# Folded key halves, 64 by 64 score tiles and joined adaLN strips in a two-layer decoder trunk

**Profiler page.** How to read it: one execution, slowest core, us unless ns; L and a number is a source line. 1 busy time by engine, 2 the same in 40 slices (tenths; PEclk the granted TensorE clock), 3 DMA queues, 4 the chain that set the end, 5 groups by cost and what they waited for, 6 DMA issues and landing times.

```text
span 2114.8 us, 36417 instructions
## 1 busy us (share of the span) xinstructions
PE 2064.1 (98%) x15579; PEld 1801.1 (85%) x15579; DVE 921.4 (44%) x1415; ACT 665.7 (31%) x1156; POOL 55.7 (3%) x95
## 2 busy tenths in 40 slices
PE   5999999999999999989999999999999999999998
PEld 2589999999999656669999999999999999985676
DVE  3544736456374322245552525343444435363223
ACT  3224534444353212245222223222222222241221
POOL 0000000000000100000000000000000000001000
PEclk8999999999999999999999999999999999999999
DMA  9972112221211878745222231313232223228522
GB/s 361 397 256 103 62 65 87 76 82 62 81 61 61 309 279 317 302 175 191 81 104 83 76 124 43 134 69 120 83 120 83 100 78 106 83 99 336 214 80 104
DMA packets 57600, 298.44 MB, mean 141 GB/s; under 512 B 6248, under 2 KB 6656, under 8 KB 30256
## 3 DMA queue, kind: packets, MB, share of 16 engines
q1 hardware_dynamic: 47760, 252.33, 32.1%
q0 software_dynamic: 8976, 43.57, 5.9%
q10 hardware_dynamic: 720, 0.36, 0.1%
HBM read 277.19 MB, written 23.11 MB: 142 GB/s over the span
## 4 chain that ended last, share of the span: by engine, by line
PE 96%; DMA 1%; DVE 1%; ACT 1%; issue 0%; DVEq 0%; ACTq 0%
PE PJ L853 57%; PE PJ L1115 15%; PE MX L1045 3%; PE PJ L1137 2%; PE PJ L880 2%; PE MX L974 2%; PE MX L1081 1%; PE MX L983 1%; PE MX L997 1%; PE MX L822 1%; DMA obuf<-in_w_front 1%; PE MX L1284 1%; PE MX L1272 1%; DMA gT<-in_g_T 1%; PE MX L1287 1%; PE MX L1247 0%
## 5 line engine op out<-in xcount | busy, mean ns | idle before, releaser
L853 PE MATMUL PJ<-h_hi,w_hi 128*128 128x272 f32 x3200 | 674.8, 292 | 0.0
L853 PE MATMUL PJ<-h_hi,w_lo 128*128 128x272 f32 x3200 | 662.3, 288 | 0.0
L853 PE MATMUL PJ<-h_lo,w_hi 128*128 128x272 f32 x3200 | 660.0, 288 | 0.0
L853 PEld LDWEIGHTS PJ<-h_hi,w_hi 128*128 128x128 f32 x3200 | 502.6, 188 | 17.1 <-issue 13.7
L853 PEld LDWEIGHTS PJ<-h_lo,w_hi 128*128 128x128 f32 x3200 | 502.6, 188 | 0.0
L853 PEld LDWEIGHTS PJ<-h_hi,w_lo 128*128 128x128 f32 x3200 | 500.0, 189 | 0.0
L1832 DVE TENSOR_TENSOR w_lo<-raw,w_hi 128x2048 fp32r<-128x2048 f32 x94 | 215.4, 2291 | 300.0 <-ACT w_hi L1386 299.6
L1115 PE MATMUL PJ<-w_hi,h_hi 128*128 128x512 f32 x448 | 183.3, 409 | 0.0
L1386 ACT ACTIVATE w_hi<-raw 128x2048 fp32r<-128x2048 f32 x94 | 179.3, 1908 | 9.4 <-PE PJ L880 7.8
L1115 PE MATMUL PJ<-w_hi,h_lo 128*128 128x512 f32 x448 | 176.5, 394 | 0.0
L1115 PE MATMUL PJ<-w_lo,h_hi 128*128 128x512 f32 x448 | 176.2, 393 | 0.0
(11 more groups left out here) (364 smaller groups left out, 2075.1 us busy)
## 6 DMA issues: line engine op xcount, KB each, us to landing
arena<-in_w_ada SPq DMA_DIRECT2D x64, 1024.0 KB, 6.5
raw<-in_w_in_mlstm SPq DMA_DIRECT2D x52, 1024.0 KB, 4.9
raw<-in_w_in_attn SPq DMA_DIRECT2D x36, 1024.0 KB, 4.9
obuf<-in_w_front SPq DMA_DIRECT2D x32, 1024.0 KB, 8.3
raw<-in_w_out_attn SPq DMA_DIRECT2D x16, 1024.0 KB, 8.5
raw<-in_w_out_mlstm SPq DMA_DIRECT2D x16, 1024.0 KB, 4.9
obuf<-in_w_in_mlstm SPq DMA_DIRECT2D x12, 1024.0 KB, 8.4
arena<-in_state_C POOLq DMA_DIRECT2D x8, 1024.0 KB, 6.7
```

The lines of the kernel that those rows point to most:

```text
L853: last = mm(PJ[:, 2 * pair + f, 0:HT], w, h[:, k, HT * f:HT * f + HT], start=(k == 0 and n == 0), stop=(k == KT - 1 and n == 2))
```

**Starting point.**

| | before |
|---|---|
| time, median of 3 (lowest to highest) | 2118.84 us (2116.89 to 2120.47) |
| the profiled execution's own time | 2116.39 us |
| its span in the trace | 2114.8 us |
| mean granted TensorE clock | 0.993 |
| TensorE matmuls busy | 2064.1 us, 98% |
| VectorE busy | 921.4 us, 44% |
| ScalarE busy | 665.7 us, 31% |
| GpSimd busy | 55.7 us, 3% |
| chain that ended last | TensorE 96% of the span |

**Computes.**

```python
d = qi + ATT_BLOCK - ki
valid = (d >= 0) & (d < WINDOW) & (blk * ATT_BLOCK - ATT_BLOCK + ki >= 0)
bias = jnp.where(valid[:, None, None], -slopes * d.astype(jnp.float32), -jnp.inf)
s = jnp.einsum('...qhgd,...khd->...hgqk', q, k) * (ATT_HEAD_DIM ** -0.5) + bias
mx = jnp.maximum(jnp.max(s, axis=-1, keepdims=True), sink)
p = jnp.exp(s - mx)
p = p / (jnp.sum(p, axis=-1, keepdims=True) + jnp.exp(sink - mx))
o = jnp.einsum('...hgqk,...khd->...qhgd', p, v)
y = (o * jax.nn.silu(z)) @ w_out
```

**Modification.** Of the 256 scores of a query, the older half counts only where the key's place is greater than the query's, and the own half only where it is not. The two halves are folded by a maximum into 128 columns before reduction, exponential and normalisation. Two transposes a tile pair are left of three or four, both pairs are turned ahead of `pv`, one ScalarE copy takes both out, and GpSimd unfolds them with a 0/1 triangle into the two halves that `pv` reads. The scores are computed as 64 by 64 tiles with the 192 keys that 64 queries can need. In the output units all four strips, the sample product and the sample sum stand at point 8.

```diff
+            def fold_out(m):
+                for x in range(16):
+                    dst = PT[x % 2].rearrange("p (b k q) -> p k b q", b=2, k=2)
+                    if x % 2 == 0:
+                        pool.wait_ge(ptf_done, val(0, 8, m, x // 2 + 1))
+                        if x:
+                            pool.wait_ge(pv_ready, val(0, 8, m, x // 2))
+                    pool.tensor_tensor(dst, ptf[:, x % 2].unsqueeze(1).broadcast_to([P, 2, 2, P]),
+                                       tri.unsqueeze(2).broadcast_to([P, 2, 2, P]), ALU.mult).then_inc(pt_done, 1)
...
-                        last = mm(MX[:, half, 256 * bl:256 * bl + 256], q0[hs, j, P * b:P * b + P],
-                                  kk[hs, P * b:P * b + 2 * P], start=True, stop=True)
+                        for c in (0, 64):
+                            last = mm(MX[c:c + 64, half, 256 * bl + c:256 * bl + c + 192], q0[hs, j, P * b + c:P * b + c + 64],
+                                      kk[hs, P * b + c:P * b + c + 192], start=True, stop=True)
...
             def p_turn(m, x):
                 pe.wait_ge(pn_ready, val(0, 32, m, 2 * x + 2))
                 if x:
-                    pe.wait_ge(pt_done, val(0, 16, m, x))
-                for c in range(0 if x // 2 % 2 else 1, 4):
-                    last = tr(MX[:, 2, P * c:P * c + P], PP[x % 2][:, c // 2, P * (c % 2):P * (c % 2) + P], ident)
+                    pe.wait_ge(ptf_done, val(0, 8, m, x // 2))
+                for bl in range(2):
+                    at = 2 * P * (x % 2) + P * bl
+                    last = tr(MX[:, 2, at:at + P], PP[x % 2][:, bl, P:2 * P], ident)
                 last.then_inc(tr_ready, 1)
...
                 if 12 <= p < 28 and p % 2 == 0:
                     p_turn(m, p - 12)
+                    p_turn(m, p - 11)
                 if p >= 14 and p % 2 == 0:
                     pv(m, (p - 14) // 2)
                 if 10 <= p < 26 and p % 2 == 0:
                     scores(m, (p - 10) // 2)
-                if 12 <= p < 28 and p % 2 == 0:
-                    p_turn(m, p - 11)
...
-                        for j, at in enumerate((5, 5, 11, 11)):
+                        for j, at in enumerate((8, 8, 8, 8)):
                             points[at].append(lambda j=j, n=n: strip(16 * (n - 7), j))
...
-                        points[5].append(lambda g=g: sample_sum(l, g))
+                        points[8].append(lambda g=g: sample_sum(l, g))
...
-                        points[14 if u < 3 else 5].append(lambda u=u: sample_product(l, u + 1))
+                        points[14 if u < 3 else 8].append(lambda u=u: sample_product(l, u + 1))
...
-                            act.wait_ge(tr_ready, val(0, 16, m, x + 1))
-                            if x >= 2 and x % 2 == 0:
-                                act.wait_ge(pv_ready, val(0, 8, m, x // 2))
-                            lead = 0 if x // 2 % 2 else P
-                            fn(PT[x % 2][:, lead:], MX[:, 2, lead:], ACT.Copy).then_inc(pt_done, 1)
+                            if x % 2 == 0:
+                                act.wait_ge(tr_ready, val(0, 16, m, x + 2))
+                                if x:
+                                    act.wait_ge(pt_done, val(0, 16, m, x))
+                                fn(ptf, MX[:, 2, :].rearrange("p (x b q) -> p x b q", x=2, b=2),
+                                   ACT.Copy).then_inc(ptf_done, 1)
...
-                                pb = PP[x % 2][:, bl, :]
+                                pb = PP[x % 2][:, bl, P:PB]
...
+                chain(tt(pb[:, :, P:2 * P], pb[:, :, P:2 * P], pb[:, :, 0:P], ALU.max))
                 dve.wait_ge(sink_set, val(0, 16, m, x + 1))
-                dve.tensor_reduce(st[:, o:o + 2], pb, AX, ALU.max, negate=True).then_inc(pmax_ready, 1)
+                dve.tensor_reduce(st[:, o:o + 2], pb[:, :, P:PB], AX, ALU.max, negate=True).then_inc(pmax_ready, 1)
...
-                    q = pb[:, bl, 0:2 * P]
+                    q = pb[:, bl, P:2 * P]
```

More of the change, by code:

```diff
@@ L104 @@
 C_NEGD, C_NEGS = C_FIX, C_FIX + 768
-C_L0 = C_NEGS + 320
+C_TRI = C_NEGS + 320
+C_L0 = C_TRI + 256
 C_CM, C_SM, C_BM = C_L0, C_L0 + 128, C_L0 + 160
@@ L141, in constants @@
     s, t = np.arange(P)[:, None], np.arange(P)[None, :]
+    c[:, C_TRI:C_TRI + P], c[:, C_TRI + P:C_TRI + 2 * P] = s > t, s <= t
     c[:, C_CM:C_CM + P] = np.where(s <= t, 0.0, BIG)
@@ L182 @@
               ("vks", 256), ("kout", P), ("ckT", 1024), ("cv", 1024), ("qs2", P + 16), ("pts", 512), ("ptn", 512),
-              ("os", P), ("sm", 32), ("tz", T), ("soft", 1540), ("negd", 768), ("negs", 320)])
+              ("os", P), ("sm", 32), ("tz", T), ("soft", 1540), ("ptf", 512), ("negd", 768), ("negs", 320), ("tri", 256)])
 A1 = offsets([("q", T), ("k", T), ("v", 2 * T), ("vtok", 4 * DV), ("wk", 4 * P), ("R", T), ("RB", TP), ("RS", 3 * TS), ("ksv", 3 * P), ("wks", 2 * P), ("wbh", 8), ("wbq", 16),
@@ L293, in trunk @@
         negd, negs = area(A0, "negd"), area(A0, "negs")
+        ptf = area(A0, "ptf").rearrange("p (x b q) -> p x b q", x=2, b=2)
+        tri = area(A0, "tri").rearrange("p (k q) -> p k q", k=2)
         q1, k1, v1 = area(A1, "q"), area(A1, "k"), area(A1, "v").rearrange("p (a t) -> p a t", a=2)
@@ L385, in trunk @@
                                                       sem("pexp_ready"), sem("pn_ready"))
-        tr_ready, pt_done, pv_ready = sem("tr_ready"), sem("pt_done"), sem("pv_ready")
+        tr_ready, ptf_done, pt_done, pv_ready = sem("tr_ready"), sem("ptf_done"), sem("pt_done"), sem("pv_ready")
         om_done, zg_done = sem("om_done"), sem("zg_done")
@@ L697, in _ @@
             pool.dma_start(area(A0, "negs"), const[:, C_NEGS:C_NEGS + 320]).then_inc(mask_in, 16)
+            pool.dma_start(area(A0, "tri"), const[:, C_TRI:C_TRI + 256]).then_inc(mask_in, 16)
+            def fold_out(m):
[7 more added lines that the diff above has]
+                                       tri.unsqueeze(2).broadcast_to([P, 2, 2, P]), ALU.mult).then_inc(pt_done, 1)
             def caches(g):
@@ L714, in store_kv @@
                     pool.dma_start(d, vks[0:TS, col:col + P]).then_inc(kv_stored, 16)
+            pool.wait_ge(mask_in, 48)
             caches(0)
@@ L727, in l0_rest @@
                 caches(r + (c + 1))
+                fold_out(it)
             with pool.Fori(0, GR - 1) as r:
@@ L731, in _ @@
             store_kv((None, GR - 1))
+            fold_out((None, GR - 1))
             pool.wait_ge(kv_stored, 32 + 64 * GR)
@@ L1941, in soft_sample @@
                 g = c if r is None else r + c
-                dve.wait_ge(mask_in, 32)
+                dve.wait_ge(mask_in, 48)
                 dve.wait_ge(ss_ready, val(0, 1, m, 1))
@@ L2058, in layer0 @@
                                 attend(m, attend_points(e, i))
-            LOOP_D = 4 + 3 + 16 * (1 + 1)
+            LOOP_D = 4 + 3 + 16 * (2 + 1)
             layer0("l0p", it0, None)
```

**After the run.**

| | before | after |
|---|---|---|
| time, median of 20 runs each (lowest to highest) | 2117.88 us (2115.74 to 2120.47) | 2121.49 us (2119.49 to 2123.63) |
| span of the profiled execution | 2114.8 us | 2118.1 us |
| mean granted TensorE clock | 0.993 | 0.991 |

The account below looks back on a forecast made before the run. TensorE, busy 98% of the span, was taken to bound the kernel, so work taken from it comes off the end. 27 us saved less 5 us of new waits gave 22 us, hence 2097 us, range 2087 to 2110.

Parts of the forecast that it names:

- 5 us of new waits: Allowance for TensorE waiting on the softmax chain in the attention, set against the 27 us saved.
- TensorE's own work in the attention: Transposes 9.6 us and scores 8.6 us less over 32 points; the turn's waits for ScalarE's copy, 3.4 us, go too.
- two turns: Transposes at attention points: the second turn's 0.41 us goes, or 0.2 us where it had three; average 0.30 us, 9.6 us.
- the scores: Attention scores on TensorE: sixteen records of 192 columns take 0.80 us, not 1.07; 0.27 us at 32 points, 8.6 us.
- an old wait of 3.4 us: In the attention, the turn's waits for ScalarE's copy, 3.4 us in all, disappear.
- The strips: In the output units, joining them saves one switch of about 0.3 us in each of 16 units, 5 us.
- earlier demand: Second pair wanted at the first turn, and TensorE 0.4 us sooner after the scores; softmax chain shrinks by about as much.
- the way to the other side: GpSimd's two unpriced unfolding products, or their memory load, keep TensorE waiting 1 us at 32 points: 2124 us; slower 0.07.

**Why the prediction was wrong.**

The forecast was 2097 us, from 27 us less work and waits on TensorE and 5 us of new waits. The kernel took 2121.49 us against 2117.88 before. The main cause of the outcome is that GpSimd's unfolding products hold up VectorE's folding maximum (it takes 0.43 us alone and up to 1.25 us beside a product), which lies in the softmax that TensorE waits for: with the products cut to 4 of 128 query columns, the other columns left out and nothing else changed, the kernel took 2101.10 us, 20.4 us less. The second cause is that both tile pairs are turned at the start of a point: with the second pair turned behind the scores as well, it took 2089.95 us. With that order alone put back and the whole unfolding done it took 2107.43 us, the shortest time of the kernels here that leave nothing out.

- The sum of TensorE's own work in the attention was right. A point's two turns were to lose 0.30 us on average, the scores 0.27 us, and an old wait of 3.4 us was to go: 21.6 us over the attention. In the trace the scores take 0.81 us (1.07 before) and the two turns 0.53 us (0.94 before, where both had four transposes), and with both causes removed the layer with the attention took 527.1 us, 22.2 less than the 549.3 before.
- The strips were sized about right: 5 us forecast, 6.7 us with that part alone on the kernel before (medians of 2111.59 and 2118.27 us) and 5.3 us between the two profiled executions.
- The step that failed is the term for new waits, 5 us. It stood on the sentence that VectorE gains a maximum but has shorter reductions and normalisations, so that the softmax chain shrinks by about as much as its deadline moves. Removing the hold-up and the order together gave 31.5 us back, where 5 had been allowed. From the first gating product of a point to the end of its last normalisation the chain took 5.90 us before (223.84 to 229.74), 6.58 us after (598.89 to 605.47) and 5.99 us with the small products (215.00 to 220.99). It did not shrink even undisturbed (from the first bias operation of a point to its last normalisation 4.83 to 5.02 us over the 32 points before, 4.87 to 5.07 us with the small products): what the reductions, exponentials and normalisations gave up, the maximum and the hand-over behind it took back.
- So the earlier demand alone, without any hold-up, cost 11.2 us and not 5 (2101.10 against 2089.95 us). Before, at the point shown below, the second pair's normalisation ended 0.2 us ahead of the first turn (229.74, 229.93), but the second pair was wanted only at the second turn, behind the output product and the scores, 2.4 us later (232.33); that slack was given away. The prediction named this earlier demand, but put a size only to the 0.4 us by which TensorE comes sooner.
- The hold-up was named as the way to the other side, GpSimd's products with their load on VectorE's memory access, at 1 us a point and 2124 us. The chance of a slower kernel and that of one within 0.2%, where the median came to lie, were put at 0.07 each, with no price for the products. The hold-up came to 20.4 us, 0.64 us a point over 32 points.

The rows of the chain's first and last operation in the three kernels. Of the kernel before, with the first and the second turn behind them:

```profile
223.84 0.86 DVE L2002 TENSOR_TENSOR obuf<-obuf,MX 64x256 f32 x2
...
229.12 0.62 DVE L1992 TENSOR_SCALAR arena<-arena,st 128x256 f32<-128x256 f32 x2
229.93 0.60 PE L983 MATMUL MX<-fix,arena 128*128 128x128 f32 x4
...
232.33 0.66 PE L983 MATMUL MX<-fix,arena 128*128 128x128 f32 x4
```

Of the changed kernel, with the held-up maximum between them:

```profile
598.89 0.87 DVE L2024 TENSOR_TENSOR obuf<-obuf,MX 64x256 f32<-64x256 f32 x2 [1.35 <-PE MX L1018]
...
600.57 1.24 DVE L2004 TENSOR_TENSOR arena<-arena 128x256 f32<-128x256 f32 x1
...
604.99 0.48 DVE L2014 TENSOR_SCALAR arena<-arena,st 128x128 f32<-128x128 f32 x2
```

Of the kernel with the small products:

```profile
215.00 0.87 DVE L2024 TENSOR_TENSOR obuf<-obuf,MX 64x256 f32 x2 [1.35 <-PE MX L1018]
...
216.72 0.43 DVE L2004 TENSOR_TENSOR arena<-arena 128x256 f32<-128x256 f32 x1
...
220.51 0.49 DVE L2014 TENSOR_SCALAR arena<-arena,st 128x128 f32<-128x128 f32 x2
```

The Trainium skill, "SBUF — State Buffer", section "Who interferes with whom", states that "a DVE instruction with two SBUF inputs contends with a GpSimd instruction that reads SBUF", that whichever issues first blocks the other for the whole instruction, that `tensor_scalar` can enter a mode that contends as well, and that an instruction with one SBUF input outside such a mode does not. By that rule the maximum waits for a product that began first, and the trace agrees: it ends 0.28 us after the product, and the bias operation with its PSUM operand keeps its 0.75 us. With the second pair turned behind the scores, a maximum that began 0.12 us ahead of a product kept its 0.43 us, and the product took 1.45 us in place of 1.28 (216.75 and 216.87 us).

The 20.4 us can be followed in part. Over the 64 maxima VectorE lost 17.1 us (44.4 us in the changed kernel, 694 ns each, against 27.3 us with the small products). TensorE's waits for the normalisation were 19.3 us in the changed kernel and 6.6 us with the small products, a difference of 12.7 us. Most of the rest agrees in size with a lower TensorE clock behind some of the waits. In the changed kernel, two waits in one point, then the matmuls behind them (timeline of TensorE):

```profile
524.70 0.44 PE L1004 MATMUL MX<-fix,arena 128*128 128x128 f32 x2 [1.16 <-DVE arena L2014]
525.74 0.44 PE L1004 MATMUL MX<-fix,arena 128*128 128x128 f32 x2 [0.60 <-DVE arena L2014]
526.92 0.79 PE L872 MATMUL PJ<-h_hi,w_hi 128*128 128x272 f32 x2
527.51 0.66 PE L872 MATMUL PJ<-h_lo,w_hi 128*128 128x272 f32 x2
527.96 0.66 PE L872 MATMUL PJ<-h_hi,w_lo 128*128 128x272 f32 x2
...
532.08 0.41 PE L872 MATMUL PJ<-h_hi,w_lo 128*128 128x272 f32 x2
532.33 0.41 PE L872 MATMUL PJ<-h_hi,w_hi 128*128 128x272 f32 x2
```

A pair of matmuls takes 0.45 us (527.51 to 527.96) in place of 0.25 us. The view by stretches of the changed kernel (busy time of each engine, then the granted clock, the third figure from the end):

```profile
250.00:255.00 5.00, 4.53 (x37) 3.22 (x38) 1.98 (x5) 0.78 (x3) 2.21 (x2) 0.66 0.00 0
380.00:385.00 5.00, 5.00 (x43) 4.13 (x38) 3.59 (x7) 1.25 (x7) 2.50 (x2) 0.66 0.00 0
525.00:530.00 5.00, 4.40 (x29) 3.92 (x28) 1.49 (x5) 0.60 (x1) 2.52 (x2) 0.70 0.01 3
```

In three places of the attention the granted clock fell to the lower of its two levels, 1.2 GHz, for part of a stretch; the missing share of 5 us is 1.7, 1.7 and 1.5 us, some 5 us together. In the kernel before and in that with the small products the granted clock is 1.00 over the whole attention. With the 12.7 us of waits that leaves some 2.7 us. An estimate for them: a record of two matmuls lasts 0.41 us where the next starts after 0.25 us, an overlap of 0.16 us that a wait cuts off, and 15 fewer waits (27 and 12) at 0.16 us are 2.4 us. That the drops and the cut overlap make up the rest is an agreement of sizes, not shown by a run of its own.

**What to carry to other kernels.**

Work that is given to GpSimd need not be free for VectorE: ask which VectorE operations will run beside it, and whether they read SBUF alone. Here one product held up an operation of 0.43 us for up to 0.8 us, in a chain that ended 0.2 us ahead of the turn. And before two steps are joined on the busiest engine, compute for each what it waits for: the engine that is 98% busy is fed by a chain that may be all but as long as its own work, and then the saved work turns into waits.

**What the runs showed of the hardware that was not expected.**

- A GpSimd product of 128x512 fp32 elements, two SBUF inputs, took 1.28 us, and where it began first excluded VectorE's `tensor_tensor` on SBUF (0.43 us alone, up to 1.25 in the changed kernel and 1.55 with the second pair turned behind the scores) and its `tensor_scalar` (0.29 us alone, up to 1.41 with the products moved behind the reductions) for as long as it ran. VectorE's `tensor_reduce` kept its 0.42 us and its `scalar_tensor_tensor` with a PSUM operand its 0.74 us (736 to 751 ns over 64).
- Moving the product to another place in the point moved the hold-up to another operation and made it dearer: 57 us of held-up normalisations in place of 17 us of held-up maxima, and 2131.54 us in place of 2121.49.
- Four 64 by 64 score tiles ran at once: 16 records of 192 columns in 0.81 us, against 8 records of 256 columns, two at once, in 1.07 us.
- TensorE's granted clock fell to 1.2 GHz behind waits of 1.2 and 0.6 us in one point, although full work lay on both sides of them, at three points of the changed kernel; at four others with the same two waits it did not.
